# The last down product of a diffusion trunk in two passes over its weights, with the final norm inside the second

**Profiler page.** One profiled execution on the slowest core, in us unless ns is written; L12 is line 12 of the kernel. 1 busy time (PEld: TensorE's weight loads), 2 busy tenths in 40 slices (PEclk: granted clock), 3 DMA queues, 4 the chain that ended last, 5 costly groups with the idle time before them and its releaser, 6 DMA issues. The chain is left out here.

```text
span 4954.7 us, 72857 instructions
## 1 busy us (share of the span) xinstructions
PE 4614.2 (93%) x31538; PEld 3423.1 (69%) x31538; DVE 2416.1 (49%) x3707; ACT 937.0 (19%) x1633; POOL 449.3 (9%) x356
## 2 busy tenths in 40 slices
PE   8998799978999999999999999888987999999997
PEld 5774466648999657777766577677765577777554
DVE  4562788855666324222235465478877432222002
ACT  3110355542222212111100111111110111111001
POOL 1120000000000002122100021100000022121000
PEclk9999799979999899999999999999998999999998
DMA  5341000031100121111234222201102211112110
GB/s 193 112 141 41 1 1 1 1 150 30 24 22 17 55 83 36 34 43 34 72 121 135 89 102 78 99 13 41 33 21 72 78 34 35 43 42 76 36 35 39
DMA packets 299945, 286.46 MB, mean 58 GB/s; under 512 B 57504, under 2 KB 258569, under 8 KB 299178
## 3 DMA queue, kind: packets, MB, share of 16 engines
q1 hardware_dynamic: 272858, 191.43, 12.7%
q0 software_dynamic: 12240, 52.43, 3.0%
q10 hardware_dynamic: 14528, 37.94, 2.1%
HBM read 223.18 MB, written 58.59 MB: 57 GB/s over the span
## 5 line engine op out<-in xcount | busy, mean ns | idle before, releaser
L549 PE MATMUL acc<-arena 128*128 128x288 f32 x7504 | 1837.3, 408 | 21.9 <-ACT arena L604 11.3
L549 PEld LDWEIGHTS acc<-arena 128*128 128x128 f32 x7504 | 1429.8, 191 | 427.7 <-issue 16.1
L676 PE MATMUL acc<-arena 128*128 128x384 f32 x2880 | 940.8, 490 | 13.2 <-PEq L126 8.0
L676 PEld LDWEIGHTS acc<-arena 128*128 128x128 f32 x2880 | 549.9, 191 | 396.8 <-issue 22.8
L809 DVE TENSOR_TENSOR arena<-acc,arena 128x576 f32<-128x576 f32 x44 | 33.3, 758 | 847.7 <-PE acc L549 847.7
L736 DVE SCALAR_TENSOR_TENSOR arena<-acc,arena 128x128 f32<-128x128 f32 (+1 forms) x96 | 47.5, 516 | 630.5 <-PE acc L676 630.5
L604 ACT ACTIVATE arena<-acc 128x576 f32<-128x576 f32 x201 | 130.7, 650 | 1079.4 <-PE acc L549 1079.4
L1176 PE MATMUL acc<-arena 128*128 128x128 f32 x1296 | 203.4, 297 | 42.3 <-DVE arena L1291 39.0
L716 ACT ACTIVATE arena<-arena 128x384 f32<-128x384 f32 x96 | 50.2, 523 | 970.8 <-DVE arena L736 810.4
L1176 PEld LDWEIGHTS acc<-arena 128*128 128x128 f32 x1296 | 166.1, 197 | 88.2 <-issue 83.3
L1252 DVE TENSOR_REDUCE arena<-acc 128x1 f32<-128x512 f32 (+2 forms) x288 | 212.1, 760 | 26.2 <-PE acc L1169 19.2
(11 more groups left out here) (317 smaller groups left out, 5281.3 us busy)
## 6 DMA issues: line engine op xcount, KB each, us to landing
arena<-in_ffn_w SPq DMA_DIRECT2D x88, 512.0 KB, 5.0
arena<-in_ada_w POOLq DMA_DIRECT2D x24, 1024.0 KB, 5.6
arena<-in_ffn_w SPq DMA_DIRECT2D x14, 1408.0 KB, 7.1
arena<-scratch_x_d ACTq DMA_DIRECT2D x32, 576.0 KB, 9.4
arena<-in_ada_w ACTq DMA_DIRECT2D x8, 2048.0 KB, 9.6
scratch_z_d<-arena SPq DMA_DIRECT2D x28, 576.0 KB, 7.8
arena<-scratch_z_d SPq DMA_DIRECT2D x28, 576.0 KB, 4.8
scratch_x_d<-arena POOLq DMA_DIRECT2D x24, 576.0 KB, 4.1
```

Of the source, the lines that this page charges most:

```text
L549: last = pe.matmul(self.k.bank(bank + h, QC), left[:, q, :], right[:, q, h * QC:(h + 1) * QC], start=(q == 0 and p not in self.ON_TOP), st ...
L676: last = pe.matmul(k.bank(3 * (m % 2) + tc, TC), weight(m, kt), src(kt)[:, cols(tc)], start=(kt == 0), stop=(kt == n_k - 1))
```

**Old kernel.**

| What | Value |
|---|---|
| median of 3 runs | 4953.65 us (4953.23 to 4959.08) |
| span of the profiled execution | 4954.7 us (its own time is among the runs and is not marked) |
| TensorE busy with matmuls (PE) | 4614.2 us, 93% |
| TensorE weight loads (PEld, overlap PE) | 3423.1 us, 69% |
| VectorE (DVE) / ScalarE (ACT) busy | 2416.1 us, 49% / 937.0 us, 19% |
| HBM read / written | 223.18 MB / 58.59 MB |

**Task.**

```python
D_MODEL, D_FF = 1024, 2816
def _rmsnorm(x, g):
    y = x * lax.rsqrt(jnp.mean(x * x, axis=-1, keepdims=True) + 1e-6)
    return y * g
def _ffn_sub(x, shift, scale, gate, g, w1, w3, w2):
    h = _rmsnorm(x, g) * (1 + scale) + shift
    return x + gate * ((jax.nn.silu(h @ w1) * (h @ w3)) @ w2)
...
for l in range(DEPTH):          # DEPTH = 2
    ...
    x = _ffn_sub(x, sh2, sc2, gt2, norm2_g[l], ffn_w1[l], ffn_w3[l], ffn_w2[l])
y = _rmsnorm(x, final_g)        # y_prompt (128 x 1024), y_sample (1024 x 1024)
```

**Patch.** The last down product goes over all 8 channel tiles twice: first for tokens 0 to 895 in two matmul chunks of 448, then for tokens 896 to 1151 in one chunk of 256. The slabs of w2 are loaded in both passes. In the second pass, after each of its first seven products, TensorE turns one block of 128 early tokens straight from `k.X` into rows in PSUM (8 transposes), ScalarE squares the rows with a sum along them and takes the root, VectorE inverts it and scales the rows by it and by the gain into one of four row buffers, and the block is stored. The last two blocks are turned after the last product, the last channel tile of each at the very end. `stage_norm` and `stage_out` go away, and so do the sums of squares over channel tiles. The lines that name semaphores are left out here.

```diff
-def stage_norm(k, norm):
...
-def stage_out(k, A, Y, rows=None):
...
-    stage_residual(k, tag + "_down", lambda kt: act_t[:, kt, :], FT, w2, H0, H0 + 2 * FT * 128, layer, 1, x_from=x_d,
-                   first=(lambda kt: g.w[FT % 2][:, kt, :] if kt < 16 else rest[:, kt - 16, :], down_in, 32),
-                   x_to=x_to, ada=ada)
+    first = (lambda kt: g.w[FT % 2][:, kt, :] if kt < 16 else rest[:, kt - 16, :], down_in, 32)
+    if Y is None:
+        stage_residual(k, tag + "_down", lambda kt: act_t[:, kt, :], FT, w2, H0, H0 + 2 * FT * 128, layer, 1, x_from=x_d,
+                       first=first, x_to=x_to, ada=ada)
+    else:
+        stage_last_down(k, A, act_t, w2, first, layer, x_d, Y)
+
+EARLY, PART = 896, 448
+BLOCKS = T // 128
+
+def stage_last_down(k, A, act_t, w2, first, layer, x_d, Y):
+    early = EARLY // 128
+    slab = [k.tiles(H0 + j * FT * 128, FT, 128) for j in range(2)]
+    junk, gain = k.at(H0 + 2 * FT * 128, D), k.at(H0 + 2 * FT * 128 + D, D)
+    row = [k.at(WB + j * D, D) for j in range(4)]
+    total, root, inv, eps = (k.at(RK0 + 16 * j, BLOCKS) for j in range(4))
...
+    acc_at = lambda i, part: 2 * i + part + 1 if i < KT else KT + i + 1
+    bank = lambda i, part: 2 * (i % 2) + part if i < KT else 4 + i % 2
+    cols = lambda i, part: slice(part * PART, (part + 1) * PART) if i < KT else slice(EARLY, T)
+    parts = lambda i: range(2) if i < KT else range(1)
+    width = lambda i: PART if i < KT else T - EARLY
+    rows_of = lambda t: k.psum[:, 1024 * (t % 2):1024 * (t % 2) + 1024]
+    with k.nc.Block() as block:
+        @block.sync
+        def _(sp):
+            def store(t):
+                sp.wait_ge(rowed, t + 1)
+                dst = Y["y_prompt"][0] if t == 0 else Y["y_sample"][0, (t - 1) * 128:t * 128, :]
+                sp.dma_start(dst, row[t % 4]).then_inc(stored[t % 4], 16)
+            for i in range(1, 2 * KT):
+                if i >= 2:
+                    sp.wait_ge(acc_ready, acc_at(i - 2, len(parts(i - 2)) - 1))
+                sp.dma_start(slab[i % 2], w2[:, :, (i % KT) * 128:(i % KT + 1) * 128]).then_inc(slab_in[i % 2], 16)
+                if i == 2:
+                    sp.dma_start(gain, A["final_g"].rearrange("(o n) -> o n", o=1).broadcast_to([128, D])).then_inc(gain_in, 16)
+                if i >= KT + 3:
+                    store(i - KT - 3)
+            for t in range(KT - 3, BLOCKS):
+                store(t)
+            for j in range(4):
+                sp.wait_ge(stored[j], 16 * len(range(j, BLOCKS, 4)))
         @block.tensor
         def _(pe):
+            def products(i):
+                if i == 0:
+                    pe.wait_ge(first[1], first[2])
+                else:
+                    pe.wait_ge(slab_in[i % 2], 16 * ((i + 1) // 2))
+                for part in parts(i):
+                    if i >= 2 and i != KT and i != KT + 1:
+                        pe.wait_ge(updated, acc_at(i - 2, part))
+                    for kt in range(FT):
+                        weight = first[0](kt) if i == 0 else slab[i % 2][:, kt, :]
+                        last = pe.matmul(k.bank(bank(i, part), width(i)), weight, act_t[:, kt, cols(i, part)], start=(kt == 0), stop=(kt == FT - 1))
+                    last.then_inc(acc_ready, 1)
+            def turn(t, kts):
+                for kt in kts:
+                    last = pe.transpose(rows_of(t)[:, kt * 128:(kt + 1) * 128], k.X[:, kt, t * 128:(t + 1) * 128], k.ident)
+                return last
+            for i in range(KT):
+                products(i)
+            for i in range(KT, 2 * KT):
+                products(i)
+                t = i - KT
+                if t < early:
+                    pe.wait_ge(updated, acc_at(KT - 1, 1))
+                    if t >= 2:
+                        pe.wait_ge(rowed, t - 1)
+                    turn(t, range(KT)).then_inc(turned, 1)
+            pe.wait_ge(updated, acc_at(2 * KT - 2, 0))
+            for t in range(early, BLOCKS):
+                pe.wait_ge(rowed, t - 1)
+                turn(t, range(KT - 1))
+            pe.wait_ge(updated, acc_at(2 * KT - 1, 0))
+            for t in range(early, BLOCKS):
+                turn(t, range(KT - 1, KT)).then_inc(turned, 1)
+        @block.scalar
+        def _(act):
+            for m in range(KT):
+                act.dma_start(k.X[:, m, :], x_d[:, m * T:(m + 1) * T]).then_inc(x_back[m], 16)
+            act.wait_ge(eps_set, 1)
+            for t in range(BLOCKS):
+                act.wait_ge(turned, t + 1)
+                act.activation(junk, rows_of(t), ACT.Square, accum_out=total[:, t:t + 1])
+                act.drain()
+                act.activation(root[:, t:t + 1], total[:, t:t + 1], ACT.Sqrt, bias=eps[:, 0:1], scale=1.0 / D).then_inc(rooted, 1)
         @block.vector
         def _(dve):
+            def update(i):
+                m = i % KT
+                if i < KT:
+                    dve.wait_ge(x_back[m], 16)
+                for part in parts(i):
+                    dve.wait_ge(acc_ready, acc_at(i, part))
+                    acc, c = k.bank(bank(i, part), width(i)), cols(i, part).start
+                    for g, c0, n in ((0, 0, NP_), (1, NP_, PART - NP_)) if c == 0 else ((1, 0, width(i)),):
+                        x = k.X[:, m, c + c0:c + c0 + n]
+                        last = dve.scalar_tensor_tensor(out=x, in0=acc[:, c0:c0 + n], scalar=k.mod[:, layer, 40 + m, g:g + 1], in1=x,
+                                                        op0=ALU.mult, op1=ALU.add)
+                    last.then_inc(updated, 1)
+            def scale_row(t):
+                dve.wait_ge(rooted, t + 1)
+                dve.reciprocal(inv[:, t:t + 1], root[:, t:t + 1])
+                if t >= 4:
+                    dve.wait_ge(stored[t % 4], 16 * (t // 4))
+                dve.drain()
+                dve.scalar_tensor_tensor(out=row[t % 4], in0=rows_of(t), scalar=inv[:, t:t + 1], in1=gain, op0=ALU.mult, op1=ALU.mult).then_inc(rowed, 1)
+            dve.memset(eps, 1e-6).then_inc(eps_set, 1)
+            for i in range(KT):
+                update(i)
+            dve.wait_ge(gain_in, 16)
+            for i in range(KT, 2 * KT):
+                update(i)
+                if i > KT:
+                    scale_row(i - KT - 1)
+            for t in range(KT - 1, BLOCKS):
+                scale_row(t)
...
-        stage_ffn(k, A, 1, NormHalves(k, k.col("norm2", 8, 8), 1, 1, k.H, "n2_1"), x_d, x_stored[3])
-        stage_norm(k, Norm(k, k.col("final", 0, 8), None, 0, k.H, "n_f"))
-        stage_out(k, A, Y)
+        stage_ffn(k, A, 1, NormHalves(k, k.col("norm2", 8, 8), 1, 1, k.H, "n2_1"), x_d, x_stored[3], Y=Y)
```

More of the change, by code:

```diff
@@ L755, in _, with stage_ffn @@
                 add(KT - 1, tc)
-def stage_ffn(k, A, layer, norm, x_d, x_stored, x_to=None, ada=None):
+def stage_ffn(k, A, layer, norm, x_d, x_stored, x_to=None, ada=None, Y=None):
     tag = f"ffn{layer}"
@@ new lines, in stage_ffn @@
+    if Y is None:
[11 more added lines that the diff above has]
+    total, root, inv, eps = (k.at(RK0 + 16 * j, BLOCKS) for j in range(4))
+    slab_in = [k.sem(f"last_slab_in{j}") for j in range(2)]
+    x_back = [k.sem(f"last_x_back{m}") for m in range(KT)]
+    gain_in, eps_set = k.sem("last_gain_in"), k.sem("last_eps_set")
+    acc_ready, updated = k.sem("last_acc_ready"), k.sem("last_updated")
+    turned, rooted, rowed = k.sem("last_rows_turned"), k.sem("last_root"), k.sem("last_row_scaled")
+    stored = [k.sem(f"last_stored{j}") for j in range(4)]
+    acc_at = lambda i, part: 2 * i + part + 1 if i < KT else KT + i + 1
[23 more added lines that the diff above has]
+                sp.wait_ge(stored[j], 16 * len(range(j, BLOCKS, 4)))
```

**After the run.** Run time went down by 0.54%.

The changed kernel takes 4928.07 us (median of 4 runs, 4924.85 to 4929.29) against 4954.22 us for the kernel before (median of 4, 4953.23 to 4959.08). The ratio is 0.9946, with a 95% interval of 0.9932 to 0.9960. The profiled execution spans 4927.5 us.

The account below looks back on a forecast made before the run. The prediction took TensorE to bound the kernel in the down product. Removing 46.4 us and putting 7.5 and 12 in its place gains 27 us, giving 4928 us, between 4921 and 4938.

Parts of the forecast that it names:

- What is removed: Behind the last down product: a 46.4 us chain of short steps in which TensorE hardly works, moved by the change.
- The matmul work stays: Down product: two chunks of 448 and one of 256 cost what three of 384 do, some 338 us; weight loads stay hidden.
- What is put in: TensorE's row in the down product: 56 transposes, about 6 us, and some 1.5 us for changes of kind.
- What is left behind: Behind the last product: update, scalings, last transposes, two square-and-root pairs and the end, 11.4 us, say 12 with hand-overs.
- The sum: Whole kernel: 46.4 us removed, 7.5 and 12 put in its place, 27 us gained.
- The supply of weights: Second pass: slabs 7.2 us, store 2.6, tight; if 14 us a step, about 4955 us; chance of slower 0.03.

**Why the prediction was right.**

The main cause: what follows the last product shrank from 46.3 us to 10.6 us, and only 6.1 us of transposes went into TensorE's stream ahead of it, 29.6 us in the trace of the stage (from the first matmul of the last down product to the end). Of these, 12.2 us come from the new row form of norm and output, 11.2 from running seven blocks of 128 tokens between the products and 6.1 from more row buffers; the last point says from which runs. The time moved by 26.1 us, from 4954.2 to 4928.1 us, where 4928 was forecast.

- **What is removed.** The prediction put 46.4 us behind the last product; the trace gives 46.3. It was right to read the tail from the last wait of VectorE on a product and not from the share of TensorE's busy time, which is 93% over the whole kernel and says nothing of this stage.
- **The matmul work stays.** It does. With the second pass alone and nothing in it, the products take 342.5 us, as in one pass, and TensorE waits for nothing between them. Chunks of 256 columns hide their weight loads, which were busy for 8.85 of 10 us beside a TensorE that never paused.
- **What is put in.** 7.5 us of transposes and changes were forecast. Seven groups of eight cost 0.87 us each, 6.1 us. The forecast took 0.42 us for four, which fits. The 1.5 us for changes from products to transposes and back rested on no row, and no run shows them: a product of 256 columns takes 9.50 us with transposes on either side and 9.50 us without.
- **What is left behind.** 12 us forecast, 10.6 measured. The forecast had two pairs of square and root in series (3.4 us); in the chain only the first is on the path (1.5 us), the second runs under the first row's scaling, and the two scalings follow each other.
- **The sum.** 27 us forecast, 29.6 us in the stage; from the kernel before beside it, 4954.2 us, that would give 4924.6 us, still inside the range. That the median moved by 26.1 us, and so met the forecast of 4928, is in part luck: the profiled execution reached the stage 2.4 us later than the one of the kernel before. In seven traces with the same program ahead of the stage its start lay between 4560.7 and 4568.2 us. The two latest are the changed kernel and a copy of it that loads 768 KB more ahead of each slab of the second pass. Whether that is chance or comes with the change stays open. The two fell back at different places, which looks like chance: one VectorE instruction starts at 490.75 us in the kernel before, 493.66 in the changed one and 489.40 in the copy, a later one at 1185.67, 1187.97 and 1190.31 us. Against it stands that each median less the stage's length is 4568.8 and 4568.7 us for these two, and 4564.1 to 4566.1 us for the five other kernels.
- **The supply of weights.** This step of the argument was wrong, though it did not enter the sum. The prediction called the second pass tight because a slab's 7.2 us and a store's 2.6 us nearly fill a step, and made it the strongest way to a slower kernel. With 768 KB more in each step the time stayed at 4927.95 us: the slabs landed after 9.6 us, the added loads after 5.2, a step is 10.37 us, and the DMA share went from 0.62 to 0.95. The transfers overlapped, so their times to landing do not add up. The share of the DMA engines in that stage was the figure to go by.
- **What the prediction did not divide.** The change's name points to the two passes, but they are the smaller part. By tails behind the last product: 46.3 us before; 40.3 with only the output's row buffers doubled; 28.0 with the row form in a single pass and no overlap; 27.9 with two passes and no overlap; 16.7 (6.1 in the stream and 10.6 behind it) with seven blocks between the products of the second pass. So 6.1 us come from row buffers, 12.2 from the row form, nothing from the second pass as such, and 11.2 from the overlap that it allows. Of these 11.2, 6.7 can be had without it: a single pass with four PSUM buffers for the rows has a tail of 21.3 us and takes 4928.3 us, a time that is not told apart from the changed kernel's.

What the row form takes away can be read from the old trace: 4.0 us for finishing the sums of squares, 5.0 for roots and their spreading, 14.6 for scaling the stream in two sweeps. A row of tokens on a partition needs one root for each partition and one sweep, straight out of PSUM, which takes over the copy that the output needed anyway. How the 12.2 us split between these, and the ends of the two stages that go away, was not measured.

**What to carry to other kernels.**

Before hiding a tail under matmuls, shorten it: here a layout in which the norm's scale is one number per partition, and enough buffers behind the transposes, gave 25.0 of the 29.6 us without a second pass over the weights, in a time not told apart from the changed kernel's. When a change does several things, take each alone, in order, and compare the stage from its own first instruction, since the program ahead of it moved by up to 7.5 us between executions. And judge whether a stream of loads keeps up by the DMA share of that stage and the time to landing under load, not by adding the times of single transfers.

**What the runs showed of the hardware.**

**The granted clock while TensorE only turns.** In the kernel before with four row buffers in its output stage, TensorE runs transposes alone there. These are stretches of 2 us from that kernel (stretch, its length, busy us and instructions of PE, PEld, DVE, ACT and POOL, granted clock, DMA share, GB/s):

```profile
4924.00:4926.00 2.00, 0.00 (x0) 0.00 (x0) 0.00 (x0) 2.00 (x6) 0.00 (x0) 0.50 0.00 0
...
4928.00:4930.00 2.00, 2.00 (x12) 2.00 (x11) 1.63 (x3) 0.00 (x0) 0.00 (x0) 0.50 0.04 8
4930.00:4932.00 2.00, 2.00 (x20) 2.00 (x19) 2.00 (x4) 0.00 (x0) 0.00 (x0) 0.99 0.64 254
4932.00:4934.00 2.00, 2.00 (x18) 1.58 (x15) 2.00 (x4) 0.00 (x0) 0.00 (x0) 1.00 1.00 406
```

TensorE had been idle under the scaling sweeps and began at 0.50, the lower level of 1.2 GHz; from 4930 us on, still with nothing but transposes, the clock is 0.99 and 1.00, the upper level of 2.4 GHz. The Trainium skill, page "TensorE: Matmul & The Clock Gate", section "Part 4: PE-mode transpose", says that the full clock does not engage for transpose mode; this run shows otherwise for this kernel's float32 transposes (the trace does not name their mode), and the run decides.

In the kernel with a single pass and the row form behind it on two PSUM buffers, TensorE waits for a scaling between bursts of transposes, and the clock falls in between (the same view):

```profile
4906.00:4908.00 2.00, 1.90 (x16) 1.66 (x16) 0.00 (x0) 0.88 (x1) 0.00 (x0) 1.00 0.00 0
...
4920.00:4922.00 2.00, 1.36 (x7) 0.96 (x6) 1.10 (x1) 1.38 (x3) 0.00 (x0) 0.50 0.34 133
```

It was 1.00 behind the products, and 0.50 at 4920 to 4922 us, where a group of eight takes 1.57 us of weight load instead of 0.86. In the second pass of the changed kernel, with the same transposes between products, it stays at 1.00. Not every such wait goes with a fall: in the kernel before, TensorE waited 1.5 to 1.7 us before each of its last three runs of transposes, and the clock was 1.00 from 4936 to 4948 us.

**Tables of ScalarE.** Square and Sqrt alternate for nine blocks, and the timeline of the changed kernel's stage has a single table load, of 1.28 us, ahead of the first root. It lies in the second pass, off the path; in the kernel with one pass and four PSUM buffers the same load, also 1.28 us, lies behind the last product and ahead of the first scaling. The Trainium skill, page "ScalarE: Activation LUTs", section "What ACT_TABLE_LOAD costs", gives about 1283 ns for such a load; the trace agrees with 1.28 us.
